# More buffers for the mixed tiles, and two gate slabs instead of three kept to the end

**Profile.** One profiled execution on the slowest core, in us unless ns is written; L12 is line 12 of the kernel. 1 busy time (PEld: TensorE's weight loads), 2 busy tenths in 40 slices (PEclk: granted clock), 3 DMA queues, 4 the chain that ended last, 5 costly groups with the idle time before them and its releaser, 6 DMA issues.

```text
span 2469.0 us, 38429 instructions; the slowest of 8 cores (2456.2 to 2469.0 us)
## 1 busy us (share of the span) xinstructions
PE 2418.8 (98%) x12804; PEld 1208.3 (49%) x12804; DVE 1674.4 (68%) x2720; ACT 500.2 (20%) x777; POOL 342.8 (14%) x313
## 2 busy tenths in 40 slices
PE   5999999999999999999999999999999999999998
PEld 4899644444444444444444444444444444444443
DVE  2677766666676877767768774444448888884866
ACT  1122133333322121121121222222220000000211
POOL 2111122222100000000000000000002233221432
PEclk9999999999999999999999999999999999999999
DMA  9865644544545556455552335454567489659562
GB/s 159 144 109 105 137 107 128 124 112 108 123 85 104 106 93 117 81 116 96 102 111 48 65 77 137 120 139 120 152 236 241 171 279 302 221 187 315 197 230 94
DMA packets 87742, 351.74 MB, mean 142 GB/s; under 512 B 7296, under 2 KB 40192, under 8 KB 58624
## 3 DMA queue, kind: packets, MB, share of 16 engines
q0 software_dynamic: 19920, 151.01, 31.8%
q1 hardware_dynamic: 58640, 189.35, 23.2%
q10 hardware_dynamic: 8992, 8.92, 1.0%
HBM read 360.79 MB, written 122.68 MB: 196 GB/s over the span
## 4 chain that ended last, share of the span: by engine, by line
PE 93%; DMA 5%; DVE 1%; issue 0%; POOL 0%; SPq 0%; DVEq 0%; ACT 0%; ACTq 0%; POOLq 0%
PE ps L311 76%; PE ps L438 9%; PE ps L328 7%; DMA mx_s<-arena 2%; DMA arena<-g_s 1%; DMA arena<-xT 1%; PE ps L349 1%; PE ps L342 0%; DVE arena L700 0%; DVE arena L635 0%; DVE arena L585 0%; POOL arena L1044 0%; DVE arena L661 0%; SPq L1095 0%; DVE arena L948 0%
## 5 line engine op out<-in xcount | busy, mean ns | idle before, releaser
L311 PE MATMUL ps<-arena 128*128 128x512 bf16 x8960 | 1940.2, 379 | 9.8 <-DVE arena L635 4.7
L311 PEld LDWEIGHTS ps<-arena 128*128 128x128 bf16 x8960 | 875.4, 98 | 1066.3 <-issue 16.7
L585 DVE TENSOR_TENSOR arena<-arena 128x1024 bf16<-128x1024 bf16 x480 | 335.5, 741 | 3.3 <-DMA arena<-wo_s 3.3
L328 PE MATMUL ps<-arena 128*128 128x256 bf16 x2048 | 232.3, 276 | 26.7 <-DMA arena<-xT 24.8
L328 PEld LDWEIGHTS ps<-arena 128*128 128x128 bf16 x2048 | 202.4, 99 | 53.6 <-issue 27.8
L438 PE MATMUL ps<-arena 128*128 128x512 bf16 x1024 | 221.2, 379 | 0.0
L448 ACT ACTIVATE arena<-ps 128x512 f32<-128x512 f32 x160 | 95.5, 597 | 587.9 <-PE ps L311 575.4
L597 DVE TENSOR_TENSOR arena<-ps,arena 128x512 f32<-128x512 f32 x160 | 109.5, 684 | 128.1 <-PE ps L311 128.0
L970 POOL DMA_DIRECT2D arena<-w_q x64 | 34.8, 544 | 1146.7 <-PE ps L311 1135.3
L602 DVE TENSOR_TENSOR arena<-arena,ps 128x512 f32<-128x512 f32 x160 | 109.9, 687 | 98.7 <-PE ps L311 87.1
L607 DVE TENSOR_TENSOR ps<-arena,ps 128x512 f32<-128x512 f32 x160 | 111.3, 696 | 87.4 <-PE ps L311 81.6
(11 more groups left out here) (63 smaller groups left out, 1014.5 us busy)
## 6 DMA issues: line engine op xcount, KB each, us to landing
arena<-w_q POOLq DMA_DIRECT2D x64, 1024.0 KB, 10.9
arena<-wo_s POOLq DMA_DIRECT2D x32, 1024.0 KB, 9.0
g_s<-arena SPq DMA_DIRECT2D x29, 1024.0 KB, 4.4
arena<-g_s SPq DMA_DIRECT2D x58, 512.0 KB, 9.4
y_s<-arena SPq DMA_DIRECT2D x32, 768.0 KB, 5.9
arena<-y_s SPq DMA_DIRECT2D x24, 1024.0 KB, 13.3
mx_s<-arena SPq DMA_DIRECT2D x64, 256.0 KB, 4.8
arena<-mx_s SPq DMA_DIRECT2D x16, 1024.0 KB, 6.8
```

Of the source, the lines that this page charges most:

```text
L311: m = e.matmul(out, lhs[:, k], rhs[:, k], start=(k == 0 and not more), stop=(k == 7), skip_group_check=more)
L328: m = e.matmul(ps[:, n % 4, 0:256], xk[:, c // 2, k // 2, (c % 2) * 128:(c % 2 + 1) * 128], wv[:, k, :], start=(k == 0), stop=(k == KC - 1))
L585: e.tensor_tensor(out=SUMF[sums_of(w)][:, k], in0=plainf(w, ai, aj), in1=plainf(w, bi, bj), op=op).then_inc(s_ws, 1)
```

**Starting point.**

| what | value |
|---|---|
| median of 3 runs (lowest, highest) | 2473.23 us (2469.26, 2473.49) |
| the profiled execution's own time; span of its slowest core | 2470.56 us; 2469.0 us |
| spans of the 8 cores | 2456.2 to 2469.0 us |
| PE busy in the slowest core | 2418.8 us (98%) |
| PE idle before the first product, waiting for x and w_v | 24.8 + 1.9 us |
| DVE, ACT, POOL busy | 1674.4, 500.2, 342.8 us |
| L635 (mixed tiles) waiting on the stores of `mx_s` | 41.0 us, 13 times |
| a steady stretch of quads: 2240 matmuls of L311 | 483.50 us |

**Computes.**

```python
# x (2, 8192, 2048) f32; one layer
p = einsum('bsd,dc->bsc', x, w_in)              # columns uA|vA|zA|xB|cB|bB|zB|gA|gB, 2048 each
v = layer_norm(gelu(vA) per head of 256)        # 8 heads
mixed = einsum('hts,bcshd->bcthd', tril(w_s), v) + b_s     # inside chunks of 128 tokens
yA = gelu(uA) * mixed * silu(zA)
yB = bB * causal_conv3(cB * xB) * silu(zB)
merged = sigmoid(gA + ba) * (yA @ w_oa) + sigmoid(gB + bb) * (yB @ w_ob)
x = layer_norm(2**0.25 * x + merged @ w_out)
```

**Patch.** The mixed tiles get 16 buffers in place of three, in places that are free at that time (three old ones, five in the area of the weight sums and its neighbour, eight in two blocks of x that are made only later, in group 11 and 12). The order is a table of slots. Tile 60 to 63 reuse the slots of tiles 55 to 58.
In the gate stage, 14 slabs do both halves in turn and only the last two are kept: quads 124 and 125 for half 0, 126 and 127 for half 1. The third buffer of sums goes. In its place the gate of quad 121 or 123 fits beside the other, so four gates stay on the chip (quads 121, 123, 126, 127); the two loads of the fourth go. The y blocks of branch 0 are loaded from quad 125 on instead of 124, since half 0's x is in use one quad longer.

```diff
-def q_g(s, tp): return 96 + 2 * s + tp if s < 13 else 122 + 3 * tp + s - 13
+def q_g(s, tp): return 96 + 2 * s + tp if s < 14 else 124 + 2 * tp + s - 14
-GATES = list(range(13)) + [14, 15, 13]
-EO = [7, 6, 0, 1, 2, 3, 4, 5]
+GATES = list(range(12)) + [12, 14, 13, 15]
+EO = [6, 7, 0, 1, 2, 3, 4, 5]
-KEPT = {(0, 0): 125, (1, 0): 126, (1, 1): 127}
+KEPT = {(0, 0): 121, (0, 1): 123, (1, 0): 126, (1, 1): 127}
+def gate_turn(i): return len([k for k in range(i % 2, i, 2) if k + 96 not in KEPT.values()])
+MX_SLOT = [8 + n % 8 for n in range(32)] + [(n - 32) % 3 for n in range(32, 52)]
+MX_SLOT += [3, 4, 5, 2, 0, 1, 6, 7, 2, 0, 1, 6]
+MX_TURN = [MX_SLOT[:n].count(MX_SLOT[n]) for n in range(64)]
+MX_ALL = [MX_SLOT.count(i) for i in range(16)]
-W_OWN = w_g(15)
-SUMS_AT[W_OWN] = FIRST_Q[W_OWN] - 1
-def sums_of(w): return 2 if w == W_OWN else w % 2
+def sums_of(w): return w % 2
-    SUMS_O = (R2_O, R2_O + 10240, T_O + 26624)
+    SUMS_O = (R2_O, R2_O + 10240)
     MX = [view(T_O + 30720 + i * 2048, 2048, F32) for i in range(3)]
+    MX += [view(R2_O + 10240 + i * 2048, 2048, F32) for i in range(3)]
+    MX += [view(R2_O + 28672 + i * 2048, 2048, F32) for i in range(2)]
+    MX += [view(XB + 5 * 8192 + i * 2048, 2048, F32) for i in range(8)]
...
 # VectorE, sums of x for half 1
+            if tp == 1 and b >= 5:
+                for m in range(8 + 4 * (b - 5), 12 + 4 * (b - 5)):
+                    e.wait_ge(s_mxs[m], 16 * MX_ALL[m])
...
 # VectorE, mixed tiles
-                if n >= 3:
-                    e.wait_ge(s_mxs[n % 3], 16 * (n // 3))
-                e.scalar_tensor_tensor(out=MX[n % 3]...
+                if MX_TURN[n] > 0:
+                    e.wait_ge(s_mxs[MX_SLOT[n]], 16 * MX_TURN[n])
+                e.scalar_tensor_tensor(out=MX[MX_SLOT[n]]...
...
 # SyncE
-        for q in range(96, 125):
+        for q in range(96, 126):
             i = q - 96
-            e.wait_ge(s_con, 4 * q + 4)
-            e.dma_start(out=g_d[i], in_=GT[i % 2]).then_inc(s_gs[i % 2], 16)
-            if q == 123:
-                load_y(0, 0, 124, 0)
-                load_y(0, 0, 124, 1)
+            if q == 125:
+                load_y(0, 0, 125, 0)
+                load_y(0, 0, 125, 1)
+            if q not in KEPT.values():
+                e.wait_ge(s_con, 4 * q + 4)
+                e.dma_start(out=g_d[i], in_=GT[i % 2]).then_inc(s_gs[i % 2], 16)
         for at in range(2, 6):
-            load_y(0, 0, 124, at)
-        for at in range(4):
+            load_y(0, 0, 125, at)
+        for at in range(6):
             load_y(1, 0, 127, at)
-        e.wait_ge(s_q, 7 * 128)
-        for k in range(2):
-            load_og(0, 1, k, 0)
-        load_y(1, 0, 127, 4)
-        load_y(1, 0, 127, 5)
```

More of the change, by code:

```diff
@@ L252, in build_program @@
     s_mx = nc.alloc_semaphore("s_mx")
-    s_mxs = [nc.alloc_semaphore("s_mxs%d" % i) for i in range(3)]
+    s_mxs = [nc.alloc_semaphore("s_mxs%d" % i) for i in range(16)]
     s_xs = nc.alloc_semaphore("s_xs")
@@ L490, in run_act @@
                         for i in range(3):
-                            e.wait_ge(s_mxs[i], 16 * len(range(i, 64, 3)))
+                            e.wait_ge(s_mxs[i], 16 * MX_ALL[i])
                     e.activation(out=SZ[k % 2], in_=bank(q, k), func=AF.Silu).then_inc(s_con, 1)
@@ L525, in run_act @@
             i = q - 96
-            gate = OG[0][0] if q == KEPT[0, 0] else GT[i % 2]
+            kept = q in (KEPT[0, 0], KEPT[0, 1])
+            gate = OG[0][q == KEPT[0, 1]] if kept else GT[i % 2]
             second(q)
@@ L531, in run_act @@
                     e.wait_ge(s_y, 128)
-                    if q == KEPT[0, 0]:
+                    if kept:
                         e.wait_ge(s_ys, 16 * 32)
                     else:
-                        e.wait_ge(s_gs[i % 2], 16 * (14 if i == 31 else i // 2))
+                        e.wait_ge(s_gs[i % 2], 16 * gate_turn(i))
                 e.activation(out=gate[:, 2 * c + t, :], in_=bank(q, k), func=AF.Sigmoid,
@@ L580, in wsum @@
                 e.wait_ge(s_v, 128)
-            elif w == W_OWN:
-                e.wait_ge(s_ys, 16 * 32)
+                for m in range(3, 6):
+                    e.wait_ge(s_mxs[m], 16 * MX_ALL[m])
             else:
@@ L632, in mix_out @@
                 e.wait_ge(s_mp, n + 1)
-                if n >= 3:
-                    e.wait_ge(s_mxs[n % 3], 16 * (n // 3))
-                e.scalar_tensor_tensor(out=MX[n % 3].rearrange("p (c t) -> p c t", c=4),
+                if MX_TURN[n] > 0:
+                    e.wait_ge(s_mxs[MX_SLOT[n]], 16 * MX_TURN[n])
+                e.scalar_tensor_tensor(out=MX[MX_SLOT[n]].rearrange("p (c t) -> p c t", c=4),
                                        in0=ps[:, 4 + i, :].rearrange("p (c t) -> p c t", c=4), scalar=pp_lnvg(dc),
@@ L887, in run_dve @@
                 tp, br = (q - 128) // 16, q // 2 % 2
-                y_sum11(br, tp, ((124, 127), (141, 143))[tp][br])
+                y_sum11(br, tp, ((125, 127), (141, 143))[tp][br])
             begin(q)
@@ L898, in run_dve @@
                 e.wait_ge(s_st, 6 * q + 3 + k)
-                if (b, r) not in KEPT:
-                    e.wait_ge(s_og[b][r][k // 2], 16 * (u + 1))
-                elif u > 0:
+                if u > 0:
                     e.wait_ge(s_og[b][r][k // 2], 16 * u)
@@ L1065, in store_mx @@
                 e.wait_ge(s_mx, n + 1)
-                e.dma_start(out=mx_d[y_uz(v_head(g, i // 2), tp)][:, 2 * (i % 2) + t, :], in_=MX[n % 3]).then_inc(s_mxs[n % 3], 16)
+                e.dma_start(out=mx_d[y_uz(v_head(g, i // 2), tp)][:, 2 * (i % 2) + t, :], in_=MX[MX_SLOT[n]]).then_inc(s_mxs[MX_SLOT[n]], 16)
         def load_mx(n):
@@ L1070, in load_mx @@
             for i in mx_tiles(h, tp):
-                e.wait_ge(s_mxs[i % 3], 16 * (i // 3 + 1))
+                e.wait_ge(s_mxs[MX_SLOT[i]], 16 * (MX_TURN[i] + 1))
             if n > 0:
@@ L1098, in load_og @@
             i = gate_at(b, o_block(u, r), o_half(u))
-            e.wait_ge(s_gs[i % 2], 16 * (i // 2 + 1))
+            e.wait_ge(s_gs[i % 2], 16 * (gate_turn(i) + 1))
             c = 1 - k
```

**Predicted.** TensorE, busy in nearly the whole span, sets the time; only its standstills and low-clock moments can be given back. 2473.2 - 11 (mixed tiles) + 1 (later y blocks) gives 2463; predicted 2462.5 us, range 2457 to 2469.

**After the run.** Run time stayed within half a per cent, down by 0.3%.

The changed kernel takes 2465.86 us in the median of 11 runs, the kernel before 2472.88 us in as many on the same chip: a ratio of 0.997, with a 95% interval of 0.996 to 0.9979. That is 7 us less, about two thirds of what was forecast. In some runs of either kernel one half of the chip was disturbed; the ratios leave those runs out, the quoted medians do not.

What follows compares the result with a forecast made beforehand.

Steps and rivals of the forecast that it cites:

- the gate part: Gate stage: worth little; TensorE waits there only 0.7 us, for a y block's sum, which stays; two gate loads go, off the path.
- The late wait: Start of quad 1: a 14.45 us store held the last mixed tiles; of 7.0 us lost, 5 to 6 come back.
- The early wait: V stage: VectorE waited for a store, so the mix waited 3.4 us; goes wholly with its clock loss, 5.4 us.
- the forecast 1 us: Cost counted for branch 0's y blocks, which start one quad (12.1 us) later with less time to land before quad 128.
- strongest case the other way: Four y blocks land late, TensorE waits several us at quads 128 and 130, then runs slowly: 2476 us; chance of slower 0.05.
- The slowest core: Slowest cores of the profile have the largest early and late waits, so the gain should show in the slowest core.

**Why the prediction was right on the direction and too high on the gain.**

The forecast was 2462.5 us, a gain of 10.7, with 2457 to 2469 as the range; the kernel took 2465.86 us, a gain of 7.0.

**What made the kernel faster.** The 7 us come from the sixteen places for the mixed tiles. With these alone the kernel took 2465.03 us beside 2465.53 for the whole change and 2472.18 for the kernel before. With the gate part alone the ratio to the kernel before was 1.0003 (0.9976 to 1.003).

**The late wait: right in cause and about right in size, wrong in what stays.** The prediction said that at quad 1 TensorE waited 4.7 us for mixed tiles and lost 2.3 more at a low clock, and that 5 to 6 of these 7.0 us would come back, since the last tiles still reuse recent places. The wait is now 1.3 us, the granted clock behind it 1.00 where it was 0.54, and quads 0 to 31 take 390.2 us in the slowest core where they took 395.0: 4.8 us (5.8 in core 5, the slowest before). What is left, 1.3 us, comes from VectorE's order of work and not, as the prediction said, from places whose stores are recent. In the changed kernel VectorE finishes its work on quad 0 (L641) and goes straight on to the last mixed tiles (L650):

```profile
287.09 0.69 DVE L641 TENSOR_TENSOR ps<-arena,ps 128x512 f32<-128x512 f32 x1 [0.17 <-DVE arena L636]
287.69 1.40 DVE L650 SCALAR_TENSOR_TENSOR arena<-ps,arena 128x512 f32<-128x512 f32 x2
291.19 0.75 DVE L650 SCALAR_TENSOR_TENSOR arena<-ps,arena 128x512 f32<-128x512 f32 x1 [2.10 <-DMA mx_s<-arena]
```

TensorE needs the bank of the first of these tiles for quad 1 and gets it at 288.45 us. The later tile did wait 2.10 us for a store, and that cost TensorE nothing, as its bank is needed two products later.

**The early wait: here the prediction failed.** It said that the wait of the mix, 3.4 us, "should go wholly, with its clock: 5.4 us". The wait went. The time did not, because the step took for granted that nothing else was as close. In the slowest core the v stage fell from 241.1 to 239.9 us. A wait for weight slab 3 had taken the old one's place, 3.9 us and 1.5 us at a lower clock behind it. In the kernel before only one core of eight waited for it, 1.3 us; in the changed kernel six did, by 2.2 to 4.7 us. In the two that did not, the forecast 5.4 us came back and more: their v stages fell from 240.6 and 242.4 us to 234.6 and 234.3.

**The main cause of the shortfall is that stores set free compete with a load that had no slack.** The three places held VectorE back, and so spread the stores. With sixteen, eight stores instead of four were issued between 76 and 101 us in the slowest core, while the DMA engines were full, and the slabs beside them took 18.2 us to land instead of 14.0. Slab 3 had 14.8 us between the release of its buffer and its first use. Two runs show it from both sides. With the stores held until slab 3 had landed, the slabs took 10.1 to 11.4 us in six cores (15.0 and 15.5 in the other two) and the kernel 2460.46, where the kernel before took 2467.79. With slab 3 in its own place and asked for early, but the stores left as they were, the wait was gone in all eight cores, the v stage took 233.9 us, and the kernel took 2460.84 us beside 2465.53 for the change as it is: 4.7 us, against the 4.2 us by which the v stage fell short of the forecast. Why the slabs took 11.4 us in one core of the changed kernel and 18.9 in another, beside eight stores in each, stays open.

The Trainium skill bears this out ("DMA: Bandwidth & Descriptors", in "Issuing engines are not separate DMA queues"): transfers asked for by SyncE, ScalarE and GpSimd run on the same 16 DMA engines and interleave. The trace agrees, with slabs asked for by GpSimd and stores by SyncE: 10.8 us to land with the stores held back, 18.2 beside them.

**The gate part: neither the forecast 1 us nor the feared several us show.** The prediction put 1 us on the later y blocks, and in its strongest case the other way it had them late and the kernel at 2476. In the changed kernel they do take longer, 17.5 us in the median instead of 9.9, but they still land in time: the y waits sum to at most 2.1 us in any core, as much as before. An effect of a few us either way is not ruled out, since the interval of the gate part alone is 0.9976 to 1.003; the spans averaged over the eight cores hint at a gain (2460.0 us with the tiles alone, 2457.7 with the whole change).

**The slowest core.** The prediction expected the gain in the slowest core, since the slow cores had the largest waits. That core, core 5, did gain 10.4 us (2469.0 to 2458.6). But the time is that of the slowest core, and the slowest was now another: core 4 went from 2462.1 to 2462.8. Its slab wait left it only 1.4 us of the early gain (v stage 241.3 to 239.9), and it lost 3.0 us behind quad 32 (1795.5 to 1798.5), 2.1 of them in waits for y blocks around 2067 us that it did not have before. With the tiles alone the same core had 2.7 us of them, so the gate part is not their cause; what is stays open. Only two cores had the long late wait, and the next slowest stood at 2464.7 us, 4.3 us below; the prediction did not ask how far the others could follow.

**What to carry to other kernels.**

More buffers for results that leave the chip do not only end a wait; they release traffic earlier. Where the DMA engines are already full, look for the load with the least time between the moment it is asked for and its first use, and compare that time with its landing time in the profile. In the kernel before, slab 3 was asked for at 83.95 us and first used at about 99.0: 15.1 us against a landing time of 14.0 was a wait about to happen. Then give that load a place of its own too, or hold the new stores until it is in. And work out the gain core by core: a wait that is taken from the slowest core counts only down to the next one.

**What the runs showed of the hardware that was not expected.**

The same two loads of 1 MB, asked for by the same engine at the same point of the program, took 10.8, 14.0 or 18.2 us to land in the cores looked at above, with the 256 KB stores beside them as the only difference made on purpose there; in the cores of one and the same kernel, beside eight stores in each, they took 11.4 to 18.9. The share of busy DMA engines was 0.97 or more from 90 to 101 us in the cores that took 10.8, 14.0 and 18.2, so that this share alone does not tell how late a load will be. And the length of a wait alone did not tell whether the clock fell: core 4 took 8.70 us for the next 64 products behind 3.93 us of waiting. Core 5 of the same run took 7.15 behind 3.71 us, the same as for the 64 ahead of the wait, at a granted clock of 1.00 throughout; core 2 took 8.81 behind only 2.23 us, with a granted clock of 0.88 from 101 to 106 us. Core 5 and then core 2:

```profile
90.60 7.15 PE L339 MATMUL ps<-arena 128*128 128x256 bf16 x64
101.45 7.15 PE L339 MATMUL ps<-arena 128*128 128x256 bf16 x64 [3.71 <-DMA arena<-w_v]
...
98.78 8.81 PE L339 MATMUL ps<-arena 128*128 128x256 bf16 x64 [2.23 <-DMA arena<-w_v]
```
